# Ten projections of one layer as three rounded passes, with the weights' remainders on GpSimd

**Profiler page.** How to read it: one execution, slowest core, us unless ns; L and a number is a source line. 1 busy time by engine, 2 the same in 40 slices (tenths; PEclk the granted TensorE clock), 3 DMA queues, 4 the chain that set the end, 5 groups by cost and what they waited for, 6 DMA issues and landing times.

```text
span 2318.0 us, 36979 instructions
## 1 busy us (share of the span) xinstructions
PE 2261.8 (98%) x14912; PEld 1893.2 (82%) x14912; DVE 1487.6 (64%) x1853; ACT 959.7 (41%) x1154; POOL 44.1 (2%) x37
## 2 busy tenths in 40 slices
PE   7999999999999999999999998999999999999999
PEld 5789998877667667766767666888999999988998
DVE  6945885974555555555555554664799877854664
ACT  3215333214444544454444443223433566654342
POOL 0000000100000000000000000020000000000000
PEclk9999999999999999999999999999999999999999
DMA  9755895765999999999999994312788344433552
GB/s 403 306 204 202 345 362 190 314 267 223 420 421 413 421 419 415 394 421 411 401 416 420 414 421 190 129 37 101 279 354 346 129 163 146 144 112 127 182 181 90
DMA packets 90430, 656.83 MB, mean 283 GB/s; under 512 B 10032, under 2 KB 10288, under 8 KB 10800
## 3 DMA queue, kind: packets, MB, share of 16 engines
q1 hardware_dynamic: 82800, 603.26, 65.8%
q10 hardware_dynamic: 7488, 51.59, 5.4%
HBM read 653.76 MB, written 1.05 MB: 282 GB/s over the span
## 4 chain that ended last, share of the span: by engine, by line
PE 84%; DVE 8%; DMA 4%; issue 2%; ACT 2%; SPq 0%; DVEq 0%; ACTq 0%
PE bank L1467 83%; DMA ring<-stream_dram 2%; DMA work<-stream_dram 2%; DVE ring_rounded L2384 1%; DVE ring L2396 1%; DVE work L2396 1%; PE bank L2049 1%; DVE rstd L2465 0%; ACT work_rounded L1112 0%; PE bank L1873 0%; DVE work L2390 0%; DVE work L2384 0%; DVE ff_mid L2390 0%; DVE work L2387 0%; DVE yT L2390 0%
## 5 line engine op out<-in xcount | busy, mean ns | idle before, releaser
L2384 DVE TENSOR_TENSOR ring_rounded<-ring,work_rounded 128x2048 fp32r<-128x2048 f32 x223 | 517.9, 2324 | 304.8 <-ACT work_rounded L1112 192.3
L1467 PE MATMUL bank<-work_rounded,proj_rounded 128*128 128x512 f32 x1000 | 308.1, 406 | 1.1 <-DVE ring_rounded L2384 1.1
L1467 PE MATMUL bank<-h_heads_rounded,work_rounded 128*128 128x256 f32 x1344 | 278.8, 280 | 0.0
L1467 PE MATMUL bank<-yT_rounded,ring_rounded 128*128 128x256 f32 x960 | 271.5, 283 | 0.0
L1467 PE MATMUL bank<-hT,ring 128*128 128x256 f32 x1088 | 248.4, 388 | 9.4 <-ACT hT L988 8.2
L1467 PEld LDWEIGHTS bank<-hT,ring 128*128 128x128 f32 x1088 | 209.5, 194 | 48.1 <-ACT hT L988 9.1
L1467 PEld LDWEIGHTS bank<-work_rounded,proj_rounded 128*128 128x128 f32 x1000 | 189.0, 190 | 46.9 <-issue 1.5
L1467 PEld LDWEIGHTS bank<-h_heads_rounded,work_rounded 128*128 128x128 f32 x1344 | 220.6, 189 | 3.0 <-issue 2.9
L1467 PEld LDWEIGHTS bank<-yT_rounded,ring_rounded 128*128 128x128 f32 x960 | 184.0, 192 | 0.0
L1105 ACT ACTIVATE work_rounded<-ring 128x2048 fp32r<-128x2048 f32 x86 | 164.3, 1911 | 7.4 <-DMA ring<-stream_dram 7.2
L1467 PE MATMUL bank<-work_rounded,ff_hid_rounded 128*128 128x512 f32 x508 | 161.8, 411 | 2.2 <-DVE work_rounded L2384 2.2
(11 more groups left out here) (338 smaller groups left out, 4200.5 us busy)
## 6 DMA issues: line engine op xcount, KB each, us to landing
ring<-stream_dram SPq DMA_DIRECT2D x477, 1024.0 KB, 7.9
work<-stream_dram SPq DMA_DIRECT2D x92, 1024.0 KB, 9.7
work<-stream_dram ACTq DMA_DIRECT2D x48, 1024.0 KB, 8.8
params<-params_dram SPq DMA_DIRECT2D x1, 1728.5 KB, 25.6
consts<-consts_dram SPq DMA_DIRECT2D x1, 1568.0 KB, 30.9
xT<-x_dram SPq DMA_DIRECT2D x1, 1024.0 KB, 5.5
out_dram<-xT SPq DMA_DIRECT2D x1, 1024.0 KB, 3.9
consts<-consts_dram SPq DMA_DIRECT2D x1, 577.0 KB, 29.3
```

What stands on the lines that cost most here:

```text
L1467: return pe.matmul(o, lhsT=a, rhs=b, start=start, stop=stop, skip_group_check=True)
L2384: return dve.tensor_tensor(o, a, b, op)
```

**Old kernel.**

| what | value |
|---|---|
| time, median of 3 runs (lowest to highest) | 2316.68 us (2316.64 to 2321.53) |
| the profiled execution: time, span | 2319.77 us, 2318.0 us |
| PE, VectorE, ScalarE, GpSimd busy | 98%, 64%, 41%, 2% of the span |
| chain that ended last | PE 84%, DVE 8%, DMA 4%, issue 2%, ACT 2% |
| granted clock, 1440 to 1520 us | 1.00 |
| records of the ten slots' products, 1435 to 1530 us | 320, 69.9 us busy |
| chain of waits where the slots end | PE to 1514.65 us, `kb0` on DVE 0.70 us from 1514.74, PE again at 1515.58 |

**Reference program.**

```python
hm = rms_norm_2(x, norm_mix[i]) * (1.0 + sc_m) + sh_m
...
proj = h @ w_in
qkv, z, b_raw, a_raw, pool_in = jnp.split(proj, [i1, i2, i3, i4], axis=-1)
qkv = jax.nn.silu(causal_dwconv(qkv, conv_w))
q, k, v = jnp.split(qkv, [GDN_QK_W, 2 * GDN_QK_W], axis=-1)
q = l2_norm(q.reshape(B, T, GDN_HEADS, GDN_DK))
k = l2_norm(k.reshape(B, T, GDN_HEADS, GDN_DK))
...
beta = jax.nn.sigmoid(b_raw.astype(jnp.float32))
g = -jnp.exp(a_log.astype(jnp.float32)) * jax.nn.softplus(
    a_raw.astype(jnp.float32) + dt_bias.astype(jnp.float32))
o = gated_delta_rule(q, k, v, g, beta)
```

**Patch.** The ten slots are no longer multiplied in float32. ScalarE copies each slot to one of three buffers in fp32r (`even_high`), GpSimd subtracts that copy and leaves the remainder in the ring slot, and PE makes three fp32r passes: rounded weight by rounded input, rounded weight by the input's remainder, remainder by rounded input. The input's rounded part is written by ScalarE's shift, its remainder by VectorE (`attention_input_low`, there already for the fourth layer). The gate weights are split once, by ScalarE and VectorE, ahead of the layer. The gate rows and slot 0 are interleaved block by block, the gate rows are turned after slot 1 instead of slot 0, and the scaling of `xT` (eight VectorE operations) moves behind the copy of the gate rows. The copies of the slots are placed between ScalarE's other work.

```diff
@@ -367,6 +368,8 @@
         decs = take(8 * P)
         egrow = take(4 * P)
         qg = take(4 * P)
+        gdn_high = [work_r[:, taken[0] + a * SLOT:taken[0] + (a + 1) * SLOT] for a in range(3)]
+        assert taken[0] + 3 * SLOT <= work_n
         kb = take(8 * P).rearrange("p (t n) -> p t n", t=NT)
         LT = take(8 * P).rearrange("p (t n) -> p t n", t=NT)
         PT = take(8 * P).rearrange("p (t n) -> p t n", t=NT)
...
@@ -873,6 +876,13 @@
 
             def even_mixers(n):
 
+                for s in range(10):
+                    at = (place[f"in{n}"] + s) % RING
+                    pool.wait_ge(*gdn_act.at(f"h{s}", 0))
+                    if s == 2:
+                        pool.wait_ge(*att_x_vec.at("h7", 0))
+                    pool.tensor_tensor(ring_r[:, at, :], ring[:, at, :], f32(gdn_high[s % 3]), ALU.subtract)\
+                        .then_inc(*gdn_pool.step(f"l{s}"))
                 pool.wait_ge(*proj_act.at("p", proj_before[n] + 9))
                 src = poolx
                 for j in range(4):
...
@@ -954,6 +964,13 @@
 
                 act.wait_ge(ones_here, 16)
                 act.activation(unread_root[:, :], const("ones")[:, 0:1], ACT.Sqrt)
+
+            def even_high(n, s):
+
+                at = place[f"in{n}"] + s
+                act.wait_ge(weights_here[at % RING], 16 * rounds_at(at))
+                act.wait_ge(weights_used, place[f"in{n}"] if s < 3 else at - 2)
+                act.activation(gdn_high[s % 3], ring[:, at % RING, :], ACT.Copy).then_inc(*gdn_act.step(f"h{s}"))
 
             def norm(n, which):
                 u = norms.index((n, which))
...
@@ -981,10 +998,12 @@
                     attention_high(n, s)
                 if which == 2:
                     return
+                if plan[n] == "even" and which == 0:
+                    even_high(n, 2)
                 shift = mod_columns(n, 3 * which)
                 for k in range(KD):
                     act.wait_ge(*norm_vec.at(f"s{k}", u))
-                    o = att_x_high if plan[n] == "odd" and which == 0 else hT
+                    o = att_x_high if plan[n] in ("even", "odd") and which == 0 else hT
                     act.activation(o[:, k, :], yT[:, k, :], ACT.Identity, bias=shift[:, k:k + 1])\
                        .then_inc(*shift_act.step(f"h{k}"))
                 if follows_final(u):
...
@@ -1256,24 +1275,33 @@
                 each_expert(act, visit)
 
             def even_mixers(n):
+                even_high(n, 3)
                 act.wait_ge(*gdn_vec.at("aabs", 0))
                 act.activation(beta.rearrange("p (t h) -> p t h", t=NT), ab[:, :, 0:4], ACT.Exp, scale=-1.0)
                 act.activation(anex, param("gdn_a_log_2"), ACT.Exp)
                 act.activation(abt[:, :, 0:4], abt[:, :, 0:4], ACT.Exp, scale=-1.0).then_inc(*gdn_act.step("e"))
                 act.wait_ge(*gdn_act.at("e", 0))
                 act.activation(abt[:, :, 0:4], abt[:, :, 0:4], ACT.Ln, bias=1.0).then_inc(*gdn_act.step("ln"))
+                even_high(n, 4)
+                even_high(n, 5)
                 act.wait_ge(*gdn_vec.at("dd", 0))
                 act.activation(dec, dec, ACT.Exp)
                 act.activation(egrow, bank(7), ACT.Exp)
                 act.activation(egc, gccol, ACT.Exp)
                 act.activation(kdf, kdf, ACT.Exp).then_inc(*gdn_act.step("dec"))
-                evacuate(n, range(6))
+                evacuate(n, range(4))
+                even_high(n, 6)
+                evacuate(n, [4])
+                even_high(n, 7)
+                evacuate(n, [5])
                 act.wait_ge(*gdn_vec.at("a3", 0))
                 act.activation(qkv[:, 0:8, :], qkv[:, 0:8, :], ACT.Silu).then_inc(*gdn_act.step("silu_qk"))
                 act.wait_ge(*gdn_act.at("silu_qk", 0))
                 act.activation(l2.rearrange("p (n t) -> p n t", n=8), qkv[:, 0:8, :], ACT.Square)\
                    .then_inc(*gdn_act.step("sq"))
+                even_high(n, 8)
                 evacuate(n, [6])
+                even_high(n, 9)
                 act.wait_ge(*gdn_vec.at("b6", 0))
                 act.activation(qkv[:, 8:12, :], qkv[:, 8:12, :], ACT.Silu).then_inc(*gdn_act.step("silu_v"))
                 act.wait_ge(*gdn_pe.at("l2", 0))
...
@@ -1456,7 +1484,10 @@
                     paired_experts()
                     with act.If(more_tokens(act)):
                         experts_again()
+                    even_high(n + 1, 0)
                     root_table()
+                    act.activation(w_ab_high[:, :], param("w_ab"), ACT.Copy).then_inc(*gdn_act.step("wab"))
+                    even_high(n + 1, 1)
                     norm(n, 2)
                 else:
                     feed_forward(n, kind)
...
@@ -1707,14 +1738,44 @@
                 pe.wait_ge(*la_vec.at("yh", l))
 
             def even_mixers(n):
+                def parts_of(s):
+                    pe.wait_ge(*gdn_pool.at(f"l{s}", 0))
+                    return [w.rearrange("p (k n) -> p k n", k=KD)
+                            for w in (gdn_high[s % 3], ring_r[:, (place[f"in{n}"] + s) % RING, :])]
+
+                def split_block(o, w, c, k, start, stop):
+                    high, low = (a[:, k, c] for a in w)
+                    mm(o, high, att_x_high[:, k, :], start, False)
+                    mm(o, high, att_x_low[:, k, :], False, False)
+                    return mm(o, low, att_x_high[:, k, :], False, stop)
+
+                def project_split(slots):
+                    for s in slots:
+                        if s >= 4:
+                            pe.wait_ge(*proj_act.at("p", proj_before[n] + s - 4))
+                        w = parts_of(s)
+                        for t in range(2):
+                            for k in range(KD):
+                                last = split_block(bank(s % 4, t * T, t * T + T), w, slice(t * P, t * P + P), k,
+                                                   k == 0, k == KD - 1)
+                        last.then_inc(weights_used, 1)
+
+                w_ab = [w[:, :].rearrange("p (k n) -> p k n", k=KD) for w in (w_ab_high, w_ab_low)]
+                first = parts_of(0)
+                pe.wait_ge(*gdn_vec.at("wab", 0))
                 for k in range(KD):
-                    normed(n, 0, k)
-                    last = mm(bank(4, 0, T)[0:8, :], param("w_ab")[:, k * 8:k * 8 + 8], hT[:, k, :], k == 0, k == KD - 1)
-                last.then_inc(*gdn_pe.step("rows"))
-                project(n, [0])
+                    pe.wait_ge(*att_x_vec.at(f"h{k}", 0))
+                    rows = split_block(bank(4, 0, T)[0:8, :], w_ab, slice(0, 8), k, k == 0, k == KD - 1)
+                    if k == KD - 1:
+                        rows.then_inc(*gdn_pe.step("rows"))
+                    for t in range(2):
+                        last = split_block(bank(0, t * T, t * T + T), first, slice(t * P, t * P + P), k,
+                                           k == 0 and t == 0, k == KD - 1)
+                last.then_inc(weights_used, 1)
+                project_split([1])
                 pe.wait_ge(*gdn_vec.at("rows", 0))
                 turn_rows().then_inc(*gdn_pe.step("ab"))
-                project(n, [1, 2])
+                project_split([2])
 
                 pe.wait_ge(*gdn_vec.at("spread", 0))
                 for tt in range(NT):
...
@@ -1723,7 +1784,7 @@
                 for m in range(8):
                     last = mm(pair[:, m * P:m * P + P], spread[:, 0, m, :], const("upto"))
                 last.then_inc(*gdn_pe.step("grows"))
-                project(n, range(3, 7))
+                project_split(range(3, 7))
 
                 pe.wait_ge(*gdn_vec.at("gcc", 0))
                 pe.wait_ge(*gdn_act.at("dec", 0))
...
@@ -2482,6 +2543,8 @@
                 u, g = norms.index((n, 2)), norm_gain(n, 2)
                 gate = mod_columns(n, 5)
                 modulation_lead(n + 1)
+                dve.wait_ge(*gdn_act.at("wab", 0))
+                tt(w_ab_low[:, :], param("w_ab"), f32(w_ab_high[:, :]), ALU.subtract).then_inc(*gdn_vec.step("wab"))
                 tt(gain_sq, g, g, ALU.mult).then_inc(*final_vec.step("sq"))
                 dve.tensor_copy(gain[:, :], g).then_inc(*norm_vec.step("gain"))
                 dve.wait_ge(*final_vec.at("sq", 0))
...
@@ -2512,11 +2575,16 @@
                 for k in range(KD):
                     stt(yT[:, k, :], xT[:, k, :], gain_both[:, k:k + 1], both_root, ALU.mult, ALU.mult)\
                         .then_inc(*norm_vec.step(f"s{k}"))
+                    for low in {0: (), KD - 1: (KD - 2, KD - 1)}.get(k, (k - 1,)):
+                        attention_input_low(n, low)
                 dve.wait_ge(norm_act.sem, norm_act.at("root", u)[1])
                 dve.reciprocal(rstd[:, :], rstd[:, :]).then_inc(norm_rstd.sem, 2)
                 norm_rstd.count += 2
                 dve.wait_ge(norm_rstd.sem, norm_rstd.count)
                 dve.wait_ge(*norm_vec.at("s7", u))
+
+            def scale_x():
+
```

(12 more changed lines are left out.)

**Effect.** New time over old: 1.0056, so slower.

The changed kernel takes 2333.11 us (median of 5 runs, 2330.53 to 2335.94) against 2320.53 us for the kernel before in the same comparison: a ratio of 1.0056, 95% interval 1.0043 to 1.0068, about 13 us slower. The profiled execution has a span of 2331.8 us (2318.0 us before).

What follows compares the result with a forecast made beforehand. TensorE was taken to bound the ten slots; of about 11 us less matrix work, 8 us would reach the end, the reciprocal becoming the bound. Forecast 2309 us, range 2304 to 2315 us.

Steps and rivals of the forecast that it cites:

- no lasting wait: In the ten slots, GpSimd's 4.55 us subtraction fits under TensorE's 5.8 us a slot, with copies leading by about two slots.
- The rival that was named: GpSimd and VectorE slow each other streaming, a remainder costs more than a slot, TensorE waits every slot: 2321 us; slower 0.10.
- Slots 5.8 us apart: On TensorE, three fp32r passes of 0.12 us make 0.36 us a product, 5.8 us a slot instead of 6.9 us.
- delay the updates of `xT` by about 2 us: At the front, VectorE waits for the gate weights' copy, behind one slot's copy and the root table on ScalarE.
- A gain of 8 us: At the end of the changed stretch, `kb0` ends near 1507.5 us instead of 1515.4 us; nothing behind it is changed.
- The reciprocal of the roots is the bound: Behind the roots, about 3 us early, the 12.95 us reciprocal ends near 1504 us, loses its slack and bounds `kb0`.
- wait 0.70 us for `kb0`: Before the change, TensorE was said to be busy through the ten slots and only behind them wait 0.70 us for VectorE.

**Why the prediction was wrong.**

- **Main cause.** GpSimd's subtractions, which read SBUF, held VectorE's operations with two inputs in SBUF, and eight of the convolution with one, until each subtraction ended, and TensorE's next products waited for them. With the ten subtractions cut from 128x2048 to 128x8 (the third pass reading the rounded part again) and nothing else in the schedule changed, the time fell from 1.0056 of that before (13 us slower) to 0.997, some 20 us; with fills as long in their place, which only write, it was 0.997 too.
- **The step that failed.** GpSimd was priced by its own length: 4.55 us for a slot, less than the 5.8 us that TensorE needs for one, so "no lasting wait". That comparison was right, and the trace names no wait of TensorE for GpSimd. What the sum put at nothing is the price to the neighbour: a subtraction of some 4.5 us can add nearly its whole length to one VectorE operation. The worst were a 128x64 remainder (2.97 us for 0.22) and a 128x8 product (4.47 us for 0.16) at the front, and eight operations of the convolution (10.96 us for 2.19). Cutting short only the two subtractions beside the first pair (slots 0 and 1) gave back 7.7 us (2325.14 us), only the two beside the convolution (slots 6 and 7) 7.9 us (2325.10 us).
- **The rule that states it.** The Trainium skill, "SBUF — State Buffer", section "Who interferes with whom", says that a VectorE instruction with two SBUF inputs contends with a GpSimd instruction that reads SBUF, not with one that only writes it; its section "Summary: rules for kernel authors" says that of the two the one that issues second is blocked until the first finishes. The trace agrees: the 128x8 product ended at 1432.45 us and the subtraction at 1432.42 us, and beside fills the eight scalings of `xT`, which have two inputs in SBUF, took 3.23 us, beside subtractions 8.99 us. This does not cover the convolution's eight operations, which read one tensor in SBUF and were held all the same.
- **The rival that was named was the wrong one.** The prediction did say that GpSimd and VectorE might slow each other, but with TensorE waiting for remainders, 2321 us and a chance of one in ten. The slowing came another way, through VectorE's own chain, and made 2333.11 us, against 2312.68 us without it.
- **What was right.** Slots 5.8 us apart were forecast, 5.65 us measured (6.9 us before). ScalarE's copy for the gate weights was to delay the updates of `xT` by about 2 us: with the subtractions cut short they begin 10.40 us after the last expert's evacuation, 8.01 us before the change. A gain of 8 us was forecast; without the holding the kernel is 0.3% faster, 7 us (interval 0.18% to 0.43%). The reciprocal of the roots is the bound there, as forecast: TensorE no longer waits for the squares (0.2 us), but 1.8 us for `kb0`, which follows the reciprocal on VectorE.
- **A small misreading.** Before the change TensorE was said to wait 0.70 us for `kb0`; that is `kb0`'s own length, and TensorE stood still from 1514.65 to 1515.58 us, 0.93 us.
- **A second loss inside the first.** TensorE's clock fell in the two long waits that the holding made. After no product in 1424 to 1434 us the granted clock was 0.50, the 1.2 GHz level, until past 1438 us, and four products took 2.08 us instead of the 1.03 us before the change; after the wait up to 1503.90 us it was 0.50 in 1504 to 1506 us, and the eight products of `l2`, the sums of squares, took 5.28 us instead of 3.60 us.

**What to carry to other kernels.**

Before elementwise work goes to an idle GpSimd, list what VectorE does in the same microseconds: small operations as much as large ones. Where the GpSimd instruction reads SBUF, a VectorE operation with two inputs in SBUF can cost as much as that instruction (4.47 us for 0.16 here), and operations with one input in SBUF are not safe either (the convolution's eight, 10.96 us for 2.19). If the lists overlap on the chain, keep the work elsewhere or place it beside VectorE operations whose tensor input is in PSUM, which were not held here. A VectorE row far above its usual length that ends when a GpSimd row ends is the sign to look for.

**What the runs showed that was not expected.**

- The price goes by what is left of the subtraction, not by the size of the held operation: of subtractions of 4.5 us, 128x8 took 4.47 us, begun 0.05 us behind the start of one, and 128x64 2.97 us, begun 1.61 us behind.
- It depends on what GpSimd does: fills that read nothing and kept GpSimd 4.67 us a slot (1420.94 to 1425.61 us) cost nothing that the time shows (2312.27 us against 2312.68 us with 128x8 subtractions). One small copy with one input, and the small operations queued behind it, were held by a fill: the copy took 1.84 us instead of 0.17 us.
- VectorE's operations on PSUM were free of it: eight of 128x128 took 2.16 us beside a subtraction, as before. So was the 128x2048 reciprocal, with one input in SBUF: 12.95 us as before, though it began at 1512.19 us and the last subtraction ended at 1515.03 us.
- The granted clock in windows of the changed kernel, from TensorE's first gap on (window, length, busy time and count of PE, PEld, VectorE, ScalarE and GpSimd, then the clock, and DMA's share and GB/s):

```profile
1424.00:1434.00 10.00, 0.00 (x0) 0.00 (x0) 8.85 (x9) 3.37 (x6) 8.42 (x2) 0.73 0.00 0
1434.00:1436.00 2.00, 1.72 (x4) 1.45 (x5) 2.00 (x6) 1.09 (x3) 0.00 (x0) 0.50 0.00 0
...
1438.00:1439.00 1.00, 1.00 (x4) 0.80 (x3) 0.00 (x0) 0.00 (x0) 0.00 (x0) 0.57 0.00 0
1439.00:1440.00 1.00, 1.00 (x6) 0.89 (x5) 0.58 (x2) 0.06 (x1) 0.00 (x0) 1.00 0.00 0
```

The products flow again from 1434.28 us, and the full clock is back only at 1439 us, so a wait of 10.6 us costs more than its own length.
